# A 31-tap depthwise conv moves from VectorE to GpSimd in a gather-heavy decoder trunk

**Trace summary.** One profiled execution on the slowest core, in us unless ns is written; L12 is line 12 of the kernel. 1 busy time (PEld: TensorE's weight loads), 2 busy tenths in 40 slices (PEclk: granted clock), 3 DMA queues, 4 the chain that ended last, 5 costly groups with the idle time before them and its releaser, 6 DMA issues. The chain is left out here.

```text
span 1781.5 us, 22728 instructions
## 1 busy us (share of the span) xinstructions
PE 1351.1 (76%) x8310; PEld 690.7 (39%) x8310; DVE 1099.9 (62%) x2760; ACT 515.7 (29%) x1295; POOL 665.8 (37%) x1028
## 2 busy tenths in 40 slices
PE   8999976679999857676888677767888766555565
PEld 4856842234564533222354343223354431111111
DVE  5510488985343748798444758798544768954444
ACT  3421232253312222225232222225332223221112
POOL 0000224434334334445333444344433445555541
PEclk9999987779999979878889889787989986787768
DMA  9643599999999999999999999999999999999996
GB/s 394 275 172 155 235 384 423 384 377 421 423 423 414 422 420 423 421 421 421 422 422 418 422 413 420 422 393 421 422 422 420 422 419 421 419 420 421 422 421 249
DMA packets 87232, 696.57 MB, mean 391 GB/s; under 512 B 10064, under 2 KB 10192, under 8 KB 11728
## 3 DMA queue, kind: packets, MB, share of 16 engines
q0 software_dynamic: 73728, 536.90, 72.7%
q1 hardware_dynamic: 13392, 158.21, 21.6%
HBM read 692.97 MB, written 2.10 MB: 390 GB/s over the span
## 5 line engine op out<-in xcount | busy, mean ns | idle before, releaser
L503 POOL DMA_INDIRECT uv_rows<-uv_in,idx x512 | 506.4, 989 | 1073.2 <-PE acc_pe L1300 828.9
L1300 PE MATMUL acc_pe<-uv_rows,diag 64*64 64x512 f32 x4096 | 620.9, 735 | 328.0 <-ACT diag L1028 311.5
L548 DVE CUSTOM_DVE_ANT_0 uv_rows<-uv_rows,h_ps 128x1024 f32<-128x1024 f32 x512 | 608.4, 1218 | 246.8 <-DMA uv_rows<-uv_in,idx 235.0
L1300 PEld LDWEIGHTS acc_pe<-uv_rows,diag 64*64 64x64 f32 x4096 | 155.4, 155 | 701.9 <-ACT diag L1028 482.0
L1021 ACT ACTIVATE gelu_b<-act_b,h_scale 128x2 f32<-128x2 f32 x255 | 75.1, 295 | 761.5 <-DVE act_b L548 741.8
L1327 PEld LDWEIGHTS bank<-h_t,w_ring 128*128 128x128 f32 x1472 | 167.8, 193 | 22.5 <-issue 20.3
L1327 PE MATMUL bank<-h_t,w_ring 128*128 128x128 f32 x1472 | 172.9, 278 | 3.0 <-issue 1.9
L1327 PE MATMUL bank<-w_ring,h_t 128*128 128x512 f32 x352 | 159.6, 607 | 5.5 <-ACTq L1069 5.5
L497 POOL TENSOR_TENSOR diag<-ident_st,gate 128x64 f32<-128x64 f32 x512 | 159.1, 311 | 10.0 <-DVE gate L937 0.5
L1028 ACT ACTIVATE diag<-diag,gelu_b 128x64 f32<-128x64 f32 x510 | 149.6, 340 | 8.3
L1066 ACT ACTIVATE area<-bank 128x512 f32<-128x512 f32 (+2 forms) x77 | 43.2, 561 | 240.8 <-PE bank L1327 166.5
(11 more groups left out here) (213 smaller groups left out, 1203.6 us busy)
## 6 DMA issues: line engine op xcount, KB each, us to landing
w_ring<-blocks_in SPq DMA_DIRECT2D x57, 2048.0 KB
uv_rows<-blocks_in SPq DMA_DIRECT2D x11, 2048.0 KB, 14.3
uv_rows<-uv_in,idx POOLq DMA_INDIRECT x512
w_ring<-blocks_in SPq DMA_DIRECT2D x3, 1024.0 KB
zq_kept<-blocks_in SPq DMA_DIRECT2D x2, 1024.0 KB, 8.2
tcon<-tile_consts_in SPq DMA_DIRECT2D x4, 432.5 KB, 12.3
xs<-x_in SPq DMA_DIRECT2D x2, 512.0 KB, 17.0
uv_rows<-blocks_in SPq DMA_DIRECT2D x1, 1024.0 KB, 9.3
```

The source lines that it names most:

```text
L503: nc.gpsimd.indirect_dma_start(uv_rows[:, slot_of(k, earlier), :, :].rearrange("p a n -> p (a n)"), None, a["uv"], bass.IndirectOffsetOnAx ...
L548: v.tensor_tensor_reduce(u_row, u_row, h_ps[:, :], 1.0, 0.0, ALU.mult, ALU.add, act_b[:, k // B % AHEAD, k % B:k % B + 1]).then_inc(sems[" ...
L1300: mm = pe.matmul(acc_pe[c * HT:(c + 1) * HT, r * BLK:(r + 1) * BLK], diag[tok, slot_of(k), :], uv_rows[tok, slot_of(k), 1, c * BLK:(c + 1) ...
```

**Timings so far.**

- time, median of 3 runs: 1773.12 us (1773.02 to 1773.52)
- profiled execution, its own time: 1783.3 us
- its span: 1781.5 us
- mean granted TensorE clock: 0.865 of full speed
- busy: TensorE matmul / VectorE / ScalarE / GpSimd: 76% / 62% / 29% / 37%
- bytes moved: 696.57 MB, mean 391 GB/s

**Reference program.**

```python
def _conformer_conv(a, b, conv_w, conv_b, ln_g, ln_b, pw_w, pw_b):
    h = a * jax.nn.sigmoid(b)
    h = jnp.pad(h, ((0, 0), (CONV_WIDTH - 1, 0), (0, 0)))          # CONV_WIDTH = 31
    h = lax.conv_general_dilated(h, conv_w[:, None, :], window_strides=(1,), padding='VALID',
                                 dimension_numbers=('NWC', 'WIO', 'NWC'),
                                 feature_group_count=D_CONV) + conv_b   # D_CONV = 256
    h = jax.nn.silu(_layernorm(h, ln_g, ln_b))
    return h @ pw_w + pw_b

def chunk(args):                                   # experts, 128 tokens at a time
    hc, ic, gc = args
    act = jax.nn.gelu(jnp.einsum('cd,chkd->chk', hc, u[ic]))
    return jnp.einsum('chk,chkd->cd', gc * act, v[ic])
```

**Change tried.** The taps run on GpSimd, both channel groups together: for each tap one product of 128x(2x128) into a scratch tile and one sum, each waiting for the one before. In the first pass they stand ahead of the first gather, and their scratch tile is the one that later holds the compressed values, so the step `cmp_kv` on VectorE waits for the whole conv. In the three passes with dense work and experts the taps stand between the gathers from the 31st on, three for each two gathers; their scratch is `conv_u`, free from `pool_mean` on. The eight conv steps go out of the plans and out of `LENGTH`, which moves the batches of expert rows among the other steps.

```diff
+TAPS_FROM = 31
...
-        "cmp_hidden_turn", "conv0", "conv1", "cmp_kv", "conv2", "conv3", "cmp_scores", "sel_scores", "sel_more",
...
+        "cmp_hidden_turn", "cmp_kv", "cmp_scores", "sel_scores", "sel_more", "sel_exps", "cmp_probs", "cmp_out",
...
+                    def conv_tap(k):
+                        shape = [P, 2, P]
+                        w = small("cw").rearrange("p (g k) -> p g k", g=2)[:, :, k:k + 1].to_broadcast(shape)
+                        tap = (cmp_vb[:, 0:4, :].rearrange("p (g a) d -> p g (a d)", g=2) if first else conv_u)
+                        if k == 0:
+                            pool.wait_ge(sems["conv_in_ready"], 1)
+                            nc.gpsimd.tensor_tensor(conv[:, :, :], hc[:, :, 0:P], w, ALU.mult).then_inc(
+                                sems["pool_taps"], 1)
+                            pool.wait_ge(sems["pool_taps"], 1)
+                            nc.gpsimd.tensor_tensor(conv[:, :, :], conv[:, :, :],
+                                                    small("cb").unsqueeze(2).to_broadcast(shape),
+                                                    ALU.add).then_inc(sems["pool_taps"], 1)
+                            pool.wait_ge(sems["pool_taps"], 2)
+                            return
+                        if k == 1 and not first:
+                            pool.wait_ge(sems["pool_mean"], 1)
+                        nc.gpsimd.tensor_tensor(tap, hc[:, :, k:k + P], w, ALU.mult).then_inc(sems["pool_taps"], 1)
+                        pool.wait_ge(sems["pool_taps"], 2 * k + 1)
+                        nc.gpsimd.tensor_tensor(conv[:, :, :], conv[:, :, :], tap, ALU.add).then_inc(
+                            sems["pool_taps"], 1)
+                        pool.wait_ge(sems["pool_taps"], 2 * k + 2)
+
                     if first:
 
+                        for k in range(CONV_W):
+                            conv_tap(k)
                         pool.wait_ge(sems["first_routed"], 1)
...
                             gather(k)
                             spread_gate(k)
+                            if not last and k >= TAPS_FROM:
+                                for n in range((k - TAPS_FROM) * 3 // 2, (k + 1 - TAPS_FROM) * 3 // 2):
+                                    if n < CONV_W:
+                                        conv_tap(n)
...
                         drain(ins, "AB")
                         wait_drained(dve, "AB")
-
-                    def conv_taps(lo, hi):
-                        for k in range(lo, hi):
-                            for g in range(2):
-                                step.settle(1)
...
-                                    ins = v.scalar_tensor_tensor(out=conv[:, g, :], in0=hc[:, g, k:k + P],
-                                                                 scalar=small("cw", g * CONV_W + k, 1),
-                                                                 in1=conv[:, g, :], op0=ALU.mult, op1=ALU.add)
...
+                        dve.sem_inc(sems["conv_in_ready"], 1)
...
                     def cmp_kv():
 
+                        if first:
+                            dve.wait_ge(sems["pool_taps"], 2 * CONV_W)
                         wait_filled(dve, "KC")
...
                     def conv_norm():
-                        pe.wait_ge(sems["conv_out"], 1)
+                        pe.wait_ge(sems["pool_taps"], 2 * CONV_W)
                         turn("CT", [conv[:, g, :] for g in range(2)])
```

More of the change, by code:

```diff
@@ L115 @@
         "rank_pairs_more3", "branch_gates", "gates2", "gates3", "look_up3", "look_up_more3", "cmp_in", "cmp_hidden",
-        "cmp_hidden_turn", "conv0", "conv1", "cmp_kv", "conv2", "conv3", "cmp_scores", "sel_scores", "sel_more",
-        "sel_exps", "cmp_probs", "conv4", "conv5", "cmp_out", "sel_turn", "win_scores", "win_more", "win_exps",
[5 rows of a table removed]
+        "cmp_hidden_turn", "cmp_kv", "cmp_scores", "sel_scores", "sel_more", "sel_exps", "cmp_probs", "cmp_out",
+        "sel_turn", "win_scores", "win_more", "win_exps", "sel_values0", "sel_values1", "sel_out", "conv_norm",
+        "win_turn", "conv_act", "win_values0", "win_values1", "win_out", "small_branches", "mix_turn", "wo0", "wo1",
+        "xa_norm", "xq0", "xq1", "xa_scores", "xa_turn", "xa_out", "xo0", "xo1", "ffn_norm", "pq0", "sub_scores0",
+        "rank0", "rank_more0", "pq1", "rank_pairs0", "rank_pairs_more0", "sub_scores1", "look_up0", "look_up_more0",
+        "gates0", "pq2", "sub_scores2", "pq3", "sub_scores3"]
 MEM_PLAN = ["mix_norm", "zq", "rank1", "rank_more1", "ab", "rank_pairs1", "rank_pairs_more1", "look_up1",
@@ L127 @@
             "rank_pairs_more3", "branch_gates", "gates2", "gates3", "look_up3", "look_up_more3", "cmp_in",
[L128 to L148, removed]
@@ new lines @@
+            "cmp_hidden", "cmp_hidden_turn", "cmp_kv", "cmp_scores", "sel_scores", "sel_more", "sel_exps",
+            "cmp_probs", "cmp_out", "sel_turn", "win_scores", "win_more", "win_exps", "sel_values0", "sel_values1",
+            "sel_out", "conv_norm", "win_turn", "conv_act", "win_values0", "win_values1", "win_out",
+            "small_branches", "mix_turn", "wo0", "wo1", "xa_norm", "xq0", "xq1", "xa_scores", "xa_turn", "xa_out",
[3 rows of a table added]
+FIRST_PLAN = ["mix_norm", "rope_tables", "zq", "mem_norm", "rope_sin", "ab", "conv_in", "zk1", "mem_turn", "zk2",
+              "mem_gain", "mem_kv0", "rope", "turn_kv", "cmp_in", "branch_gates", "mem_kv1", "cmp_hidden",
+              "sel_scores", "sel_more", "cmp_hidden_turn", "sel_exps", "mem_kv2", "cmp_kv", "sel_turn", "conv_norm",
+              "cmp_scores", "win_scores", "win_more", "win_exps", "mem_kv3", "cmp_probs", "conv_act", "sel_values0",
+              "sel_values1", "cmp_out", "win_turn", "sel_out", "win_values0", "win_values1", "win_out",
+              "small_branches", "mix_turn", "wo0", "wo1", "mem_kv4", "xa_norm", "mem_kv5", "xq0", "xq1", "xa_scores",
+              "mem_kv6", "xa_turn", "mem_kv7", "xa_out", "xo0", "xo1", "keep_warm", "ffn_norm", "pq0", "sub_scores0",
+              "rank0", "rank_more0", "rank_pairs0", "rank_pairs_more0", "look_up0", "look_up_more0", "pq0_later",
+              "pq1", "sub_scores0_later", "rank0_later", "rank_more0_later", "rank_pairs0_later",
+              "rank_pairs_more0_later", "look_up0_later", "look_up_more0_later", "pq2", "gates0", "sub_scores1",
+              "pq3", "sub_scores2", "sub_scores3"]
@@ L153 @@
              "first_out"]
-LENGTH = {"mix_norm": 4, "ab": 4, "zq": 4, "zk1": 4, "zk2": 4, "conv_in": 0, "conv": 2, "rope": 3, "branch_gates": 0,
+LENGTH = {"mix_norm": 4, "ab": 4, "zq": 4, "zk1": 4, "zk2": 4, "conv_in": 0, "rope": 3, "branch_gates": 0,
           "sel_exps": 0, "win_exps": 0, "sel_values": 4, "win_values": 4, "turn_kv": 5, "rank": 3, "rank_more": 2, "rank_pairs": 3, "rank_pairs_more": 3, "look_up": 3, "look_up_more": 3,
@@ L198 @@
     "vector_step", "kv_rope_done", "cmp_in_built", "h_scaled", "cmp_max_taken", "cmp_probs_ready",
-    "sel_scored", "win_scored", "o_mixed", "conv_out", "conv_var", "conv_affine", "conv_silu",
+    "sel_scored", "win_scored", "o_mixed", "conv_var", "conv_affine", "conv_silu",
     "x_mixed", "x_attended", "norm_var", "norm_rstd", "xs_max", "xs_probs", "experts_ranked", "mem_gained",
-    "rope_reduced", "zeroed", "routed",
+    "rope_reduced", "zeroed", "routed", "conv_in_ready", "pool_taps",
     "scalar_step", "norm_squares", "norm_std", "x_normed", "z_copied", "gate_exp", "b_exp", "q_turned",
@@ L950, in first_out @@
                                                op0=ALU.mult, op1=ALU.mult).then_inc(sems["out_ready"], 1)
-                    taps = [CONV_W * i // 8 for i in range(9)]
                     steps = {
@@ L968, in _ @@
                     }
-                    for i in range(8):
-                        steps[f"conv{i}"] = lambda i=i: conv_taps(taps[i], taps[i + 1])
                     for i in range(4):
```

**After the run.** Change in run time: +2.3%.

The changed kernel takes 1814.69 us (median of four runs, 1812.25 to 1818.05) against 1773.07 us: 1.0227 times the time, 95% interval 1.0211 to 1.0242, so 41.6 us slower.

A forecast was written before the change was run, and what follows sets the result against it. The prediction took the transfers to bound the kernel from about 245 us on, and the order of dependent work in the first pass. Sum: 1773 + 9 (first pass) + 6 (later passes) - 2 (freed VectorE) = 1786 us, range 1770 to 1812.

The forecast's parts named there:

- the freed VectorE buys almost nothing there: From about 245 us on: transfers bound the kernel, so taking 62 tap operations per pass off VectorE gains 2 us in all.
- The first pass: 62 operations take 53 us: First pass: 62 dependent GpSimd operations at 0.85 us end the conv near 82.5 us; the compressed keys and TensorE wait: +9 us.
- A gather with one and a half taps takes 4.0 us: Three later passes: 4.0 us per gather against one row per 3.08 us; over 21 rows GpSimd falls 20 us behind.
- Ten slots at 3.08 us are 31 us of lead: Three later passes: the lead lets the queue thin but mostly not run dry; +2 us per pass, +6 us in all.

**Why the prediction had the direction and missed the size.**

The main cause of the 41.6 us: in the passes with dense work and experts, GpSimd issued its gathers too late for the transfer queue, and nearly all of that loss arose in the last two of these three passes. With 30 of the 31 taps of the three passes and their wait left out, the kernel took 1782.5 us, so about 32 us of the 41.6 hang on them. Half of that is the pace, three taps for each two gathers: with that pace, but the wait moved to where it costs nothing, the kernel took 1798.5 us, 16 us over the kernel without those taps. The other half is the wait of 8.8 us for a scratch tile in the third and the fourth pass, and only because it met that pace: the wait alone, with no taps after it, cost 1.9 us, which is not resolved. Another 5 to 7 us are the first pass; where the last 3 to 5 us come from is not shown.

- *From about 245 us on the transfers bound this kernel, and the freed VectorE buys almost nothing there (2 us allowed).* Right, and even the 2 us did not show. With no taps but the first in the later passes, VectorE was freed and GpSimd barely loaded, and the kernel was still 9.3 us slower than before, of which the first pass accounts for 5 to 7 us.
- *The first pass: 62 operations take 53 us, the conv ends near 82.5 us, +9 us.* The mechanism held: 0.61 us per product and 0.72 us per sum, and the conv ended at 80.64 us. That its end came so near the forecast is in part luck: a product and its sum took 1.50 us undisturbed, by which it would have ended near 75.6 us, and GpSimd's slowing beside VectorE, which the prediction did not have, added the other 5 us. The term was too large: with the first pass alone changed the kernel lost 4.7 us, and with the first pass alone put back it gained 6.7 us. In the trace the pass falls back by 6.2 us, as TensorE waits 6.7 us for the conv before its turn, not the 8.6 us by which the conv ended later.
- *A gather with one and a half taps takes 4.0 us against a pace of 3.08 us; over 21 rows GpSimd falls 20 us behind.* The gathers came every 3.7 us. From the gather of row 31 to that of row 52 of the third pass the kernel before took 63.7 us, the one with the taps at this pace but no wait 78.2 us, and the changed one 87.6 us. So the pace alone left GpSimd 14 us behind, less than forecast; the wait of 8.8 us for the scratch tile, which the prediction does not mention, made it 24 us.
- *Ten slots at 3.08 us are 31 us of lead, so the queue mostly does not run dry: +2 us in each of the three passes, +6 us.* This is the step that failed. It measured 16 us for the pace alone and about 32 us with the wait. Ten slots count every row that has been gathered and not given back, in the queue or already landed and being used; the transfers can live only on those still in the queue. With the later passes as before, a row gathered between 735 and 825 us landed 17.5 us after its issue (median): that is about how long the queue could last, not 31 us. Nor did it have to run dry for the rate to fall. With 14 us of lag and an estimated 3.6 rows in the queue the transfers ran at 390 GB/s over these 90 us, and with 24 us of lag and 2.0 rows at 346 GB/s, against 422 GB/s and 7.1 rows without the taps. With one tap per gather, begun nine rows earlier and with no wait for the scratch tile, they ran at 413 GB/s with 4.8 rows, and the whole conv on GpSimd cost 1785.5 us, 3.0 us from the kernel without those taps. Why the pace alone cost more in one pass than in another (0.9 to 7.3 us in the executions that were traced) stays open.

Neither the amount of work on GpSimd nor its meeting VectorE explains the loss of the later passes: with one tap per gather GpSimd does the same taps in each pass, 834.6 us busy against 836.4, and the 29 us between 1814.7 and 1785.5 us are gone. That run changed pace, start and wait together; moving the wait alone gave back 16 us of the 29, and pace and start were not taken apart from each other. Nor is it that a late conv held up TensorE: its one wait for the conv, 6.7 us, lies in the first pass.

**What to carry to other kernels.**

An engine that feeds a transfer queue is not free because it is 37% busy: what counts is its time per issue with the new work (here 3.7 us) against the time in which a row leaves the queue (here 3.1 us), and any wait put between two issues. Price the lead by the rows still in the queue (here 17.5 us from issue to landing), not by the number of buffers (here 31 us). And two small delays do not add: a wait that cost 1.9 us while the issuer could make it up cost 16 us once it had no time left to do so.

**What the runs showed of the hardware.**

GpSimd and VectorE slowed each other in the first pass. In the kernel after, GpSimd's operations, 0.72 and 0.61 us by themselves, took 2.65 and 2.55 us beside VectorE's two products of 128x2048 on `uv_rows`, and VectorE's products and sums of 128x160, 0.32 us before, took 0.77 us beside GpSimd's taps. Beside these shorter operations GpSimd kept its own time (0.61 and 0.72 us from 43.42 us on). Timelines of GpSimd and of VectorE in the kernel after:

```profile
36.58 0.61 POOL L524 TENSOR_TENSOR cmp_vb<-hc,smalls 128x256 f32<-128x256 f32 x1
37.27 2.65 POOL L526 TENSOR_TENSOR conv<-conv,cmp_vb 128x256 f32<-128x256 f32 x1
40.00 2.55 POOL L524 TENSOR_TENSOR cmp_vb<-hc,smalls 128x256 f32<-128x256 f32 x1
```

```profile
36.99 5.08 DVE L671 TENSOR_TENSOR uv_rows<-uv_rows,fixed 128x2048 f32<-128x2048 f32 x2 [7.93 <-ACTq L1081]
...
45.75 0.77 DVE L704 TENSOR_TENSOR area<-area 128x160 f32<-128x160 f32 x1
```

The Trainium skill, SBUF — State Buffer, section "SBUF: two separate sides", says that a VectorE operation with two SBUF inputs and a GpSimd operation that reads SBUF take turns on a shared pair of ports, each for a whole instruction; the trace agrees for the slowed operations: the added times (1.9 us on GpSimd, 0.45 us on VectorE) are somewhat under the length of one instruction of the other engine (2.3 us for VectorE's product before the change, 0.6 to 0.7 us for GpSimd's taps). Why GpSimd lost nothing beside the shorter operations is not shown.

On GpSimd a product with a broadcast operand was quicker than a sum of two full tiles of the same 256 columns: 0.61 against 0.72 us. It is the operand and not the kind of operation: the sum with the broadcast bias, in the first tap, also took 0.61 us.
